# Two transformer blocks on one core: the head's shift and scale in four units of 512 features

## What was changed

Each head unit loads, instead of 1,024 columns of one part of `mod`, 512 columns of the shift and the same 512 of the scale. After one unit the turns 2s and 2s+1 and the six half slots 6s to 6s+5 (one feature quarter for three chunks) can go. `HEAD` is reordered to that, the loads of x and the small vectors come earlier, the engines' programs of the head are looped over the four units, all head units use PSUM bank 7, and all turns but the last use bank 6. The work on angles and lambdas moves into unit 1. `MAC_AT` has six multiply-adds in the head instead of ten and four more from q = 61 on.

```diff
-        HEAD = [(c, s) for half in (0, 2) for c in range(3) for s in (half, half + 1)]
+        HEAD = [(c, s) for s in range(4) for c in range(3)]
-        HEAD_BANK = (7, 5, 7, 6)
+        HEAD_BANK = (7, 7, 7, 7)
@@ ada_load
-            v = ada_part(u)
-            src = wada_v[:, kt, v * 1024:v * 1024 + 1024] if isinstance(u, int) else ...
+            if ada_head(u):
+                src = wada_v[:, kt, 0:4096].rearrange("p (v n) -> p v n", v=2)[:, :, 512 * u:512 * u + 512]
+                dst = ada_slot(u, kt).rearrange("p (v n) -> p v n", v=2)
@@ head_out
-            first_out(act, first_pieces[c], 16 + 4 * c)
-        MAC_AT = list(range(14, 24)) + [24, 25, 27, 28, 29, 31, 32, 33, 35, 36] + [37, 39, 41, 43, 45, 47] + \
-            [49, 52, 54, 56] + sorted(list(range(57, 88)) + [59, 63, 67, 71, 75, 79, 83, 86])
+            first_out(act, first_pieces[c], 20 + 2 * c)
+        MAC_AT = [21, 21, 22, 22, 23, 23] + [24, 25, 26, 27, 28, 31, 33, 34, 35, 36] + [37, 39, 41, 43, 45, 47] + \
+            [49, 52, 54, 56] + sorted(list(range(57, 88)) + [59, 61, 63, 65, 67, 69, 72, 75, 78, 81, 84, 86])
@@ loads (SyncE)
+            for u in range(4):
+                for kt in range(KT):
+                    ada_load(sp, u, kt)
+                    if u == 0 and kt in (1, 4):
+                        h = kt // 4
+                        sp.dma_start(Xv[:, h, :], x[0, h * P:(h + 1) * P, :]).then_inc(S("x_in"), 16)
+                    elif u == 0 and kt > 1:
+                        for _ in range(3):
+                            next(small, None)
+                    if kt in (9, 12, 15):
+                        head_sp(sp, 3 * u + kt // 3 - 3)
...
@@ ScalarE
+            for s in range(4):
+                for q in range(6 * s, 6 * s + 4):
+                    head_hi(act, q)
+                for kp in (2 * s, 2 * s + 1):
+                    prep(act, kp)
+                for q in (6 * s + 4, 6 * s + 5):
+                    head_hi(act, q)
...
+            head_out(act, 0)
@@ VectorE
+            for s in range(4):
+                mine = [kt for kt in range(KT) if not ada_on_pe(s, kt)]
+                if s == 0:
+                    mine = mine[-3:]
+                for i, kt in enumerate(mine):
+                    ada_mac(dve, s, kt)
+                    if s and i < 2:
+                        head_lo(dve, 6 * s - 2 + i)
...
+                    if i >= len(mine) - 3:
+                        head_lo(dve, 6 * s + i - len(mine) + 3)
+                ada_out(dve, s)
+                dve.wait_ge(S("ada_out"), s + 1)
+                dve.scalar_tensor_tensor(SCOL[:, 4 * s:4 * s + 4], MODC[:, 16 + 4 * s:20 + 4 * s], 1.0,
+                                         PV[:, V_N1 + 4 * s:V_N1 + 4 * s + 4], ALU.add, ALU.mult).then_inc(S("scol"), 1)
+                dve.wait_ge(S("scol"), s + 1)
+                for kp in (2 * s, 2 * s + 1):
+                    prep(dve, kp)
+                head_lo(dve, 6 * s + 3)
+            head_mac(dve, 21)
+            for q in (22, 23):
                 head_lo(dve, q)
                 head_mac(dve, q)
@@ TensorE
+            for s in range(4):
...
+                prep(pe, 2 * s)
+                ada_reduce(pe, s)
+                prep(pe, 2 * s + 1)
+                for q in range(6 * s, 6 * s + 6):
+                    head_pe(pe, q)
+                    if s < 3 and q == 6 * s + 2:
+                        ada_matvec(pe, s + 1, 3)
+                if s < 3:
+                    for kt in (7, 11):
+                        if ada_on_pe(s + 1, kt):
+                            ada_matvec(pe, s + 1, kt)
```

More of the change, by code:

```diff
@@ L307, in build_program @@
         wada_v = w_ada[0].rearrange("(p k) n -> p k n", k=KT)
-        def ada_part(u):
-            return (2, 0, 3, 1)[u] if isinstance(u, int) and u < 4 else u
         def ada_head(u):
@@ L348, in ada_load @@
                     ge(sp, S("ada_mac"), ada_done(v, k) + 1)
-            v = ada_part(u)
-            src = wada_v[:, kt, v * 1024:v * 1024 + 1024] if isinstance(u, int) else \
-                wada_v[:, kt, bass.ds(u * 1024, 1024)]
-            sp.dma_start(ada_slot(u, kt), src).then_inc(head_in[t % 12] if ada_head(u) else ada_in[kt % 4], 16)
+            if ada_head(u):
+                src = wada_v[:, kt, 0:4096].rearrange("p (v n) -> p v n", v=2)[:, :, 512 * u:512 * u + 512]
+                dst = ada_slot(u, kt).rearrange("p (v n) -> p v n", v=2)
+            else:
+                dst = ada_slot(u, kt)
+                src = wada_v[:, kt, u * 1024:u * 1024 + 1024] if isinstance(u, int) else \
+                    wada_v[:, kt, bass.ds(u * 1024, 1024)]
+            sp.dma_start(dst, src).then_inc(head_in[t % 12] if ada_head(u) else ada_in[kt % 4], 16)
         def ada_landed(eng, u, kt):
@@ L404, in ada_matvec @@
                 pe.wait_ge(S("kx_zero"), 1)
-                ge(pe, S("ada_out"), u - 1)
+                ge(pe, S("ada_out"), u)
                 pe.matmul(PS[:, HEAD_BANK[u], 0:8], KX[:, 0:P], KX[:, P:P + 8], start=True, stop=False)
@@ L416, in ada_out @@
             dve.wait_ge(S("ada_red"), u + 1)
-            v = ada_part(u)
-            sl = slice(v * 8, v * 8 + 8) if isinstance(u, int) else bass.ds(u * 8, 8)
-            dve.tensor_tensor(MODC[:, sl], PS[:, bank, 0:8], BADA[:, sl], ALU.add).then_inc(S("ada_out"), 1)
+            if ada_head(u):
+                mod, b = (t[:, 0:32].rearrange("p (v n) -> p v n", v=2)[:, :, 4 * u:4 * u + 4] for t in (MODC, BADA))
+                src = PS[:, bank, 0:8].rearrange("p (v n) -> p v n", v=2)
+            else:
+                sl = slice(u * 8, u * 8 + 8) if isinstance(u, int) else bass.ds(u * 8, 8)
+                mod, b, src = MODC[:, sl], BADA[:, sl], PS[:, bank, 0:8]
+            dve.tensor_tensor(mod, src, b, ALU.add).then_inc(S("ada_out"), 1)
         def ada_kts(part, s8):
@@ L894, in go @@
                 if who == "pe":
-                    ge(eng, S("h_dve"), kp - 1)
+                    if kp < 7:
+                        ge(eng, S("h_dve"), kp)
+                    else:
+                        eng.wait_ge(S("ada_out"), 4)
                 turn_split(eng, who, kp, tally, lambda j, h: XN[:, h, (2 * kp + j) * P:(2 * kp + j + 1) * P],
-                           lambda kt: SCOL[:, kt:kt + 1], lambda kt: MODC[:, kt:kt + 1],
-                           (6, 4, 6, 4, 7, 6, 7, 6)[kp])
+                           lambda kt: SCOL[:, kt:kt + 1], lambda kt: MODC[:, kt:kt + 1], 6 if kp < 7 else 7)
             return go
@@ L1673, in block1_beside @@
             if act:
+                at(25, lambda e: head_out(e, 1))
                 at(27, lambda e: head_out(e, 2))
@@ L2121, in small_loads @@
                 for i, v in enumerate((lambda_q1_2, lambda_k1_2, lambda_q2_2, lambda_k2_2)):
-                    sp.dma_start(WK[0:1, i * P:(i + 1) * P], v.rearrange("l n -> (l n)").rearrange("(a n) -> a n", a=1))\
+                    sp.dma_start(WK[0:1, 1536 + i * P:1536 + (i + 1) * P], v.rearrange("l n -> (l n)").rearrange("(a n) -> a n", a=1))\
                       .then_inc(S("set_in"), 16)
@@ L2132, in _ @@
             small = small_loads()
[L2133 to L2145, removed]
+            for u in range(4):
                 for kt in range(KT):
                     ada_load(sp, u, kt)
[L2148 to L2152, removed]
+                    if u == 0 and kt in (1, 4):
[6 more added lines that the diff above has]
+                        head_sp(sp, 3 * u + kt // 3 - 3)
+                    if u == 1 and kt == 8:
                         sp.wait_ge(S("rel_t"), 1)
@@ L2156, in _ @@
                 ada_load(sp, *mac_of(m))
-            for i in (10, 11):
-                head_sp(sp, i)
             block1_input(sp, "sp", None)
@@ L2202, in _ @@
             prep_norm(act, "act", ty, chain)
[L2203 to L2208, removed]
-            prep = prep_w_in("act", ty)
[L2210 to L2223, removed]
+            prep = prep_w_in("act", ty)
+            for s in range(4):
[6 more added lines that the diff above has]
+                if s == 0:
+                    act.wait_ge(S("ang"), 1)
+                    act.activation(TRIG[:, 1], TR0[:, 48:96].rearrange("p (h i) -> p h i", h=2), ACT.Sin)
+                    act.activation(TRIG[:, 0], TR0[:, 96:144].rearrange("p (h i) -> p h i", h=2), ACT.Sin)\
+                       .then_inc(S("trig"), 1)
+                    act.wait_ge(S("lam_dot"), 1)
+                    act.activation(TR0[0:1, 24:28], TR0[0:1, 144:148], ACT.Exp).then_inc(S("lam_exp"), 1)
+            head_out(act, 0)
             block1_input(act, "act", block1_beside(act, "act", ty))
@@ L2229, in _ @@
             prep_norm(act, "act", ty, chain, x0=0)
-            act.wait_ge(S("scol"), 3)
+            act.wait_ge(S("scol"), 5)
             run_up(act, "act", prep_turn("act", None, None, ty))
@@ L2261, in macs @@
                         ada_mac(dve, u, kt)
-            macs(0, range(KT))
-            macs(1, range(3))
```

(118 more changed lines are left out.)

## The computation

```python
mod = silu(c) @ w_ada + b_ada                 # 2048 -> 12288
sh1, sc1, g1, sh2, sc2, g2 = split(mod, 6)    # 2048 each
h = rmsnorm(x, norm1_g) * (1.0 + sc1) + sh1   # 256 x 2048
proj = h @ w_in                               # contraction over the 2048 features
q_sb, k_sb, v_sb, q_ds, k_ds, v_ds, q_ix, k_ix, w_ix = split(proj, ...)
# attention, w_out, conv_ffn with sh2/sc2/g2, then the second block
```

## Where the time went without the edit

| what | value |
|---|---|
| time, median of 3 runs | 2229.59 us (2226.11 to 2230.08) |
| profiled execution's own time | 2231.27 us |
| its span in the trace | 2229.5 us |
| TensorE (PE) busy | 2130.6 us, 96% |
| VectorE (DVE) busy | 1457.6 us, 65% |
| ScalarE (ACT) busy | 1029.3 us, 46% |
| GpSimd (POOL) busy | 135.2 us, 6% |
| mean granted TensorE clock | 0.985 of full |
| DMA, mean over the span | 207 GB/s |

### One profiled run, no edit

One profiled execution on the slowest core, in us unless ns is written; L12 is line 12 of the kernel. 1 busy time (PEld: TensorE's weight loads), 2 busy tenths in 40 slices (PEclk: granted clock), 3 DMA queues, 4 the chain that ended last, 5 costly groups with the idle time before them and its releaser, 6 DMA issues.

```text
span 2229.5 us, 31100 instructions
## 1 busy us (share of the span) xinstructions
PE 2130.6 (96%) x12048; PEld 1865.8 (84%) x12048; DVE 1457.6 (65%) x2156; ACT 1029.3 (46%) x1536; POOL 135.2 (6%) x117
## 2 busy tenths in 40 slices
PE   4889999997999999998999999999999999999997
PEld 4778888787999999997888888888778988888876
DVE  5968997886677577656576666445466655455566
ACT  2234454534444445444455544444555544445454
POOL 0100000012000000000020201000001110000100
PEclk9999999998999999999999999999999999999999
DMA  9979797594777678547556555534434545444443
GB/s 355 390 276 340 237 371 279 186 334 139 233 231 231 206 238 267 179 132 264 187 182 191 160 173 171 160 128 151 157 144 175 184 148 192 147 145 140 170 162 121
DMA packets 244378, 461.17 MB, mean 207 GB/s; under 512 B 14751, under 2 KB 154253, under 8 KB 243725
## 3 DMA queue, kind: packets, MB, share of 16 engines
q1 hardware_dynamic: 244236, 459.22, 60.6%
HBM read 457.05 MB, written 2.12 MB: 206 GB/s over the span
## 4 chain that ended last, share of the span: by engine, by line
PE 82%; DVE 8%; issue 3%; DMA 3%; ACT 2%; SPq 1%; POOL 0%; DVEq 0%; ACTq 0%; POOLq 0%
PE PS L296 18%; PE PS L303 18%; PE PS L298 17%; PE PS L1238 7%; PE PS L1239 7%; PE PS L1243 7%; PE PS L1109 2%; DVE WLO L287 2%; DVE AD L383 1%; DMA AD<-w_ada 1%; DMA BIG<-w_ada 1%; ACT WHI L279 1%; PE PS L1052 1%; PE PS L1117 1%; PE PS L394 1%
## 5 line engine op out<-in xcount | busy, mean ns | idle before, releaser
L287 DVE TENSOR_TENSOR WLO<-RAWT,WHI 128x1024 fp32r<-128x1024 f32 (+5 forms) x694 | 832.2, 1204 | 416.6 <-ACT WHI L279 416.3
L279 ACT ACTIVATE WHI<-RAWT 128x1024 fp32r<-128x1024 f32 (+5 forms) x694 | 691.6, 1015 | 339.2 <-PE PS L1243 203.9
L296 PE MATMUL PS<-WHI,HH 128*128 128x512 f32 (+4 forms) x1944 | 778.1, 400 | 31.5 <-ACT WHI L279 15.4
L298 PE MATMUL PS<-WHI,HLO 128*128 128x512 f32 (+4 forms) x1944 | 756.7, 389 | 0.0
L303 PE MATMUL PS<-WLO,HH 128*128 128x512 f32 (+4 forms) x1944 | 518.7, 389 | 4.0 <-DVE WLO L287 4.0
L296 PEld LDWEIGHTS PS<-WHI,HH 128*128 128x128 f32 x1944 | 370.5, 191 | 109.4 <-issue 23.2
L303 PEld LDWEIGHTS PS<-WLO,HH 128*128 128x128 f32 x1944 | 369.3, 190 | 75.9 <-DVE WLO L287 6.7
L298 PEld LDWEIGHTS PS<-WHI,HLO 128*128 128x128 f32 x1944 | 371.4, 191 | 63.3
L1238 PE MATMUL PS<-HH,WHI 128*128 128x256 f32 x1376 | 331.6, 281 | 8.3 <-POOL HLO L975 4.7
L1239 PE MATMUL PS<-HLO,WHI 128*128 128x256 f32 x1376 | 330.2, 281 | 0.0
L1238 PEld LDWEIGHTS PS<-HH,WHI 128*128 128x128 f32 x1376 | 261.6, 190 | 10.1 <-POOL HLO L975 6.2
(11 more groups left out here) (283 smaller groups left out, 1624.3 us busy)
## 6 DMA issues: line engine op xcount, KB each, us to landing
RAWT<-w_up SPq DMA_DIRECT2D x168, 512.0 KB, 4.8
AD<-w_ada SPq DMA_DIRECT2D x152, 512.0 KB, 6.1
RAWT<-w_in SPq DMA_DIRECT2D x72, 1024.0 KB, 5.2
RAWT<-w_out SPq DMA_DIRECT2D x96, 512.0 KB, 4.2
RAWT<-w_down SPq DMA_DIRECT2D x86, 512.0 KB, 4.8
RAWT<-w_in SPq DMA_DIRECT2D x40, 924.0 KB, 4.9
BIG<-w_ada SPq DMA_DIRECT2D x40, 512.0 KB, 10.3
RAWT<-w_in SPq DMA_DIRECT2D x16, 832.0 KB, 4.5
```

What stands on the lines that cost most here:

```text
L279: act.activation(WHI[:, (q % HL) * GR:(q % HL) * GR + size], r, ACT.Copy).then_inc(S("hi_done"), 1)
L287: dve.tensor_tensor(WLO[:, (q % HL) * GR:(q % HL) * GR + size], r, h.bitcast(F32), ALU.subtract)\
L296: pe.matmul(o, lh, wh, start=first and bank not in seen, stop=False)
L298: pe.matmul(o, ll, wh, start=False, stop=False)
```

## Timing with the edit

Run time went up by 0.74%.

The changed kernel takes 2242.28 us (median of 7 runs, 2238.27 to 2246.01), the kernel before on the same chip 2226.11 us (7 runs, 2219.90 to 2230.08; three of them gave the 2229.59 us above). The ratio is 1.0074, 95% interval 1.0055 to 1.0094: slower by 12 to 21 us. The profiled execution has a span of 2240.2 us.

A forecast was written before the change was run, and what follows sets the result against it. Bound first by w_ada's arrival and VectorE, then TensorE. Last multiply-add at 138 us, product at 144, head's end at 144 + 16 + 2 = 162: 7 us gained, less 2 for moved multiply-adds, net 5; 2224.5 us, range 2213 to 2234.

The forecast's parts named there:

- The tail is halved: Head's product after the last multiply-add: six half slots left behind the last unit instead of 12, 16 us less.
- Ten more us of VectorE work: VectorE ahead of the last multiply-add: about seven more residues at 1.10 us and two more turns at 1.1 us.
- Reduction, addition and turn are exposed: Head units: each exposes these to VectorE for about 4 us, three times before the last multiply-add, 12 us.
- About 10 us of early idling are filled: VectorE early in the head: x and the vectors come sooner, so about 10 us of idling are filled.
- The sum: Head up to the last multiply-add: 22 us of added VectorE work and exposure against about 10 us of idling filled.
- The last multiply-add at 138 us: Head on VectorE: last multiply-add estimated at 138 us, against 126.13 before, and the first product behind it at 144.
- Four multiply-adds moved later: Four multiply-adds of 1.29 us each move from the head to a later stretch, charged about 2 of their 5 us.
- The strongest way to the other side: VectorE waits 6 us instead of 4 per unit, early idling isn't filled, late multiply-adds count fully: 2235 us; slower 0.24.

## Afterwards

### Why the prediction was wrong

A gain of 5 us was forecast, and the kernel became 16.2 us slower. In the terms used here, a unit makes shift and scale of 512 features with multiply-adds on VectorE and a reduction on TensorE; its turns apply them, which releases a quarter of the head's product: six half slots of 12 matmuls. A residue is the rest of a weight behind its rounded part; VectorE makes it from ScalarE's rounding. The head's end is the first matmul of the fourth column chunk.

The main cause of the loss: in each unit VectorE, working in order, stood behind two residues of the quarter before, which could not be made until TensorE had finished the first half slot of the new quarter. These waits came to 12.0 us. With the two residues placed four multiply-adds later in the unit they were gone, the head ended 12.1 us sooner, and the ratio to the kernel before fell from 1.0074 to 1.0031 (medians 2229.73 and 2221.39 us). (The copy of the lambdas, moved in the same run, kept its wait: 3.0 us instead of 3.3.) The whole loss was 17.0 us at the head's end.

The clock has a part in these 12.0 us that is not shown: the first half slot took 5.1 us at half clock, a later one 2.70, so up to 2.4 us of each unit's 3.5 us wait would go at full clock. That is an estimate; no run had this half slot at full clock. Moving the residues ended the waits at half clock.

Point by point:

- *The tail is halved: six half slots behind the last unit, 16 us and 2 for the slower clock.* Right: 169.65 to 187.61 us is 18.0 us.
- *Ten more us of VectorE work come ahead of the last multiply-add.* Right: VectorE was busy 103.7 us until then, against 92.8 before.
- *Reduction, addition and turn are exposed for about 4 us in each of three units.* Right in size: VectorE waited 2.56 us for the reduction and 1.21 us for the second turn each time. They cost that much because TensorE was at its lower clock: a reduction takes 3.6 us then and 1.84 at full clock. With unused full-width matmuls ahead of the reductions two of the three later units took 2.3 and 1.9 us less, and the third 0.8 more.
- *About 10 us of early idling are filled.* This failed. VectorE was idle for 25.37 of the first 40 us, against 23.95 before, and then waited 7.2 us in all for the small vectors' transposes, which stood on TensorE behind a matrix-vector product whose load landed at 37.8 us. With these transposes moved ahead of that product, the head ended 3.4 us sooner, not 7, since VectorE then waited for the unit's last load and the reduction; the time was no better (ratio to before 1.0076, with the change alone 1.0074).
- *The sum names no other wait.* This is the step that failed most: the residues were counted by their duration, seven more at 1.10 us, and taken to run whenever VectorE came to them; the lambdas' copy was not counted. Both have producers: the residues ScalarE's rounding with its ring of four buffers, and so TensorE (12.0 us of waiting), the copy TensorE (3.3 us). The diff had the order in plain sight (`if s and i < 2: head_lo(...)`, ahead of most of the unit's multiply-adds).
- *The last multiply-add at 138 us.* It came at 162.5: VectorE's busy time grew by 10.9 us as forecast, its idle time by 25.5 us instead of 2. From 40 us on it waited 12.0 us for residues, 11.3 for reductions and second turns, 7.2 for the transposes and 3.3 for the lambdas; before, 9.4 us in all, mostly for transfers.
- *Four multiply-adds moved later cost about 2 us.* Not tested alone. The lag of 17.0 us at the head's end was 18.7 at 365 us and 17.4 at 418. In four other runs with the same move it grew by 0.1 us at most up to 365 us; the 1.6 us here came where the clock fell once (granted clock 0.91 between 220 and 240 us). So they cost next to nothing.
- *The strongest way to the other side, 2235 us*, named the right kind of cause (VectorE, in order, waiting for TensorE) but put it on the reduction and second turn, 6 us instead of 4. These were 3.8; the wait was elsewhere. Its second condition, that early idling isn't filled, came true. By its own terms its sum is wrong: 2 us more in three units, 10 us not filled and 3 us more for the multiply-adds make 2243.5 us, not 2235. That this is near the measured 2242.28 is luck, as the 6 us and the multiply-adds' share did not come and the residues' 12.0 us stood in no term.

With the residues moved, the transposes sooner and full-width matmuls in the gaps, the kernel took 2224.80 us against 2223.03 before, ratio 1.0006 (0.9985 to 1.0028). So the halved tail was real, but even then it only paid for what the finer units expose; the last 2.5 us of lag at the head's end stay open.

The Trainium skill (Perfetto Trace Analysis, Optimization Strategy) says to find the gaps on the engine in question within its regime and to look for what updates the semaphore behind each. That is the reading that tells the cause here: busy shares of the whole span hardly moved (TensorE 95% against 96%, VectorE 65% both), while the list of VectorE's waits within the head named it.

### What to carry to other kernels

When an instruction stream is regrouped into finer units, price each instruction on an in-order engine by when its input can exist, not by its duration: go back through its producer and the producer's ring of buffers. An instruction that waits for the batch just released belongs behind independent work, not right after the release. Halving a tail by finer units also doubles the handshakes; count them at the clock that the engine has after its pauses.

### What the runs showed of the hardware

TensorE's clock fell though the engine was kept occupied. Into a pause of some 8 us, behind 3.5 us of other one-column matmuls, 27 matmuls of one column were put (54 in the trace). Until the reduction behind them ended at 97.4 us the engine stood idle for 0.25 us only, yet the granted clock, 1.00 between 65 and 81 us, was 0.50 from 82 us on; the added matmuls took 0.216 us each and the reduction 3.41. With 30 matmuls of 512 columns at the same place the clock fell likewise (0.50 from 82 to 84 us), but was 1.00 again from 85 to 94, and the reduction took 1.84 us: the two levels of 1.2 and 2.4 GHz. The Trainium skill (TensorE: Matmul & The Clock Gate, What's actually happening) says that the clock is set by how busy the engine has recently been; the trace agrees for the full-width matmuls, under which it rose again, and shows that one-column matmuls in a row were not enough here.

Long products of 128x256 matmuls ran at one of two paces in either kernel, at a granted clock of 1.00. Between 630 and 730 us eight of ScalarE's roundings in turn, which kept step with the matmuls, took 22.61 us in the kernel before and 21.76 in the changed one; between 770 and 900 us it was the other way round. What sets the pace is open. It moved the lag between the two traces by some 7 us and back, so one trace's span says little about a change of a few us; the loss was read at the head's end and from the medians.
